# Four gate units of the merge stage placed between the products of y's head norm

### Which function is being tuned?

```python
mu = jnp.mean(y, axis=-1, keepdims=True)
var = jnp.mean(jnp.square(y - mu), axis=-1, keepdims=True)
y = (y - mu) * lax.rsqrt(var + LN_X_EPS)
y = y.reshape(bsz, s, D_RWKV) * ln_x_w.astype(f32) + ln_x_b.astype(f32)
...
y = y + bonus.reshape(bsz, s, D_RWKV)
return y.astype(r.dtype) * g              # out_a;  g = sigmoid(gd) @ w_lora_g
...
merged = (jax.nn.sigmoid(ga + bg_a) * (out_a @ w_proj_a[i])
          + jax.nn.sigmoid(gb + bg_b) * (out_b @ w_proj_b[i]))
x = x + merged @ w_out_mix[i]
```

### What was edited?

The head norm of y is written out in a block of its own, which also makes the first four gate units (both gates of q = 0 and q = 1). Their sums stay in banks 2, 3, 6 and 7 until the merge reads them; y's own products use banks 0, 1, 4, 5, and the gate products of y take the banks of the variances after the Ln has read them. The units of the merge are fetched in another order, so that these four come first. The split of x into `act_hi` and `act_lo` is made in this block in place of the merge's. The merge stage is left with 20 units and written without hardware loops. So that x's split has room beside the recurrence's tensors, those are placed from the right end of SBUF; the memory tensor takes y's place and is loaded behind the merge's weights.

```diff
+EARLY_GATES = 4
+MERGE_ORDER = [1, 2, 4, 5, 0, 3] + list(range(6, 3 * C))
...
-        head_norm(y, block_avg[:], ln_eps[:, 0:1], center=True, products=gate_products, finish=finish_y)
+        y_banks, gate_banks = (0, 1, 4, 5), (2, 3, 6, 7)
...
+            def _(sp):
+                w.load_stage(sp, EARLY_GATES)
+            def _(pe):
+                def act_there(c):
+                    pe.wait_ge(pre_lo.sem, pre_lo.at(c + 1))
+                def gates(u):
+                    w.multiply(pe, None, u, None, psum[:, gate_banks[u], :], (act_hi, act_lo),
+                               before_chunk=None if u else act_there).then_inc(w.unit_done.sem, 1)
+                for j in range(4):
+                    nc.tensor.matmul(psum[:, y_banks[j], :], block_avg[:], y[:, j, :], start=True, stop=True).then_inc(gn_mean.sem, 1)
+                gates(0)
+                for j in range(4):
+                    pe.wait_ge(gn_square.sem, gn_square.at(j + 1))
+                    nc.tensor.matmul(psum[:, y_banks[j], :], block_avg[:], y_sq[:, j % 2, :], start=True, stop=True).then_inc(gn_var.sem, 1)
+                gates(1)
+                for j in range(4):
+                    cols = slice(j * P, (j + 1) * P)
+                    pe.wait_ge(gn_log.sem, gn_log.at(j + 1))
+                    nc.tensor.matmul(psum[:, y_banks[j], :], lora[:, 1, cols], R(G_), start=True, stop=False)
+                    nc.tensor.matmul(psum[:, y_banks[j], :], lora[0:32, 2, cols], rw[0:32, G_ + 1, 1:T + 1], start=False, stop=True).then_inc(gate_product.sem, 1)
+                gates(2)
+                gates(3)
+            def _(act):
...
+                for c in range(5):
+                    act_hi_step(c)
+                square(0)
+                act_hi_step(5)
+                square(1)
+                act_hi_step(6)
+                act_hi_step(7)
+                w.hi_step(act, None, w.AHEAD, None)
+                square(2)
+                square(3)
+                w.hi_step(act, None, 1 + w.AHEAD, None)
...   (Ln of the four variances, Exp of the four logs)
+                for u in range(2, EARLY_GATES):
+                    w.hi_step(act, None, u + w.AHEAD, None)
+            def _(dve):
...
+                act_lo_step(0)
+                for j in range(4):
+                    centre(j)
+                    act_lo_step(j + 1)
+                for c in range(5, C):
+                    act_lo_step(c)
+                w.lo_step(dve, None, w.AHEAD, None)
+                w.lo_step(dve, None, 1 + w.AHEAD, None)
...   (y times rstd; scale and shift; lo_step 2; add bonus; times gate; lo_step 3)
...
             def _(sp):
-                sp.dma_start(mem_sb[:, :, :], mem_t).then_inc(mem_loaded.sem, 16)
-                w.load_stage(sp, 3 * C)
+                w.load_stage(sp, 3 * C - EARLY_GATES)
+                sp.wait_ge(pre_lo.sem, pre_lo.at(len(operands)))
+                sp.dma_start(mem_sb, mem_t).then_inc(mem_loaded.sem, 16)
             def _(pe):
-                with pe.Fori(0, C // turn) as i:
-                    for q in range(turn):
+                for q in range(C):
+                    if q >= 2:
+                        pe.wait_ge(merged_f.sem, q - 1)
...
-                        for g in range(2):
+                    for g in units_of(q)[1:]:      # range(1) for q < 2, range(3) behind
```

More of the change, by code:

```diff
@@ L191, in fresh, with sb @@
             return name if uses[name] == 1 else f"{name}_{uses[name]}"
-        def sb(name, shape, dt=F32, c=None):
+        def sb(name, shape, dt=F32, c=None, side="left"):
             name = fresh(name)
-            return (c or ctx).enter_context(nc.sbuf_tensor(name, shape, dt))
+            return (c or ctx).enter_context(nc.sbuf_tensor(name, shape, dt, side=side))
         def sig(name):
             return Signal(ctx, nc, name)
-        weights = Weights(ctx, nc, units, {names.index("u_conv"): CONV_ORDER})
+        weights = Weights(ctx, nc, units, {names.index("u_conv"): CONV_ORDER, names.index("u_merge"): MERGE_ORDER})
         gates_dram = nc.dram_tensor("gates_dram", [GBLOCKS, P, N_KEYS * GT], F32).ap()
@@ L1655, in build_program @@
         y = sb("rwkv_out", [P, 4, T], F32)
-        conv_out = sb("conv_out", [P, 4, T], F32)
+        tail_stack = ExitStack()
+        ctx.enter_context(tail_stack)
+        conv_out = sb("conv_out", [P, 4, T], F32, tail_stack)
+        acts_stack = ExitStack()
+        tail_stack.enter_context(acts_stack)
+        act_hi = sb("act_hi", [P, C, T], F32R, acts_stack)
+        act_lo = sb("act_lo", [P, C, T], F32R, acts_stack)
         rwkv_stack = ExitStack()
         ctx.enter_context(rwkv_stack)
-        rw = sb("rwkv_projections", [P, RWKV_SLABS, T + 1], F32, rwkv_stack)
@@ L1661, in build_program @@
-        vecs = sb("rwkv_vectors_sb", [P, 64], F32, rwkv_stack)
+        rw = sb("rwkv_projections", [P, RWKV_SLABS, T + 1], F32, rwkv_stack, "right")
+        vecs = sb("rwkv_vectors_sb", [P, 64], F32, rwkv_stack, "right")
         mu, kkv, kav, rkv, a0v, lnw, lnb = vecs[:, 0:15], vecs[:, 16:20], vecs[:, 20:24], vecs[:, 24:28], vecs[:, 28:32], vecs[:, 32:36], vecs[:, 36:40]
-        block_ones = sb("block_ones", [P, P], F32, rwkv_stack)
-        block_avg = sb("block_average", [P, P], F32, rwkv_stack)
@@ L1665, in build_program @@
[L1665 to L1673, removed]
@@ L1674, in build_program @@
-        act_lo = sb("act_lo", [P, C, T], F32R, acts_stack)
-        w0_row = sb("rwkv_w0", [1, T], F32, acts_stack)
-        sum_masks = sb("decay_sum_masks", [P, 2, P], F32, acts_stack)
+        block_ones = sb("block_ones", [P, P], F32, rwkv_stack, "right")
+        block_avg = sb("block_average", [P, P], F32, rwkv_stack, "right")
+        lora = sb("rwkv_lora", [P, 3, T], F32, rwkv_stack, "right")
+        ln_eps = sb("rwkv_eps", [P, 1], F32, rwkv_stack, "right")
+        mid_decay = sb("mid_decay", [P, 2, 4, TT], F32, rwkv_stack, "right")
@@ L1677, in build_program @@
+        kk = sb("rwkv_kk", [P, 4, T], F32, rwkv_stack, "right")
+        bb = sb("rwkv_b", [P, 4, T], F32, rwkv_stack, "right")
+        bonus = sb("rwkv_bonus", [P, 4, T], F32, rwkv_stack, "right")
+        prep_stack = ExitStack()
+        rwkv_stack.enter_context(prep_stack)
+        w0_row = sb("rwkv_w0", [1, T], F32, prep_stack, "right")
+        sum_masks = sb("decay_sum_masks", [P, 2, P], F32, prep_stack, "right")
         rwkv_loaded = sig("rwkv_loaded")
@@ L2005, in build_program @@
             s.base += 4
+        prep_stack.close()
         acts_stack.close()
@@ L2423, in build_program @@
         gate_product, out_step = sig("rwkv_gate_ready"), sig("rwkv_out_step")
[L2425 to L2441, removed]
@@ L2442, in build_program, with act_hi_step, square, act_lo_step @@
-        head_norm(y, block_avg[:], ln_eps[:, 0:1], center=True, products=gate_products, finish=finish_y)
+        act_hi = sb("act_hi", [P, C, T], F32R, tail_stack)
+        act_lo = sb("act_lo", [P, C, T], F32R, tail_stack)
+        y_banks, gate_banks = (0, 1, 4, 5), (2, 3, 6, 7)
+        with ExitStack() as local, nc.Block() as block:
+            y_sq = sb("y_squares", [P, 2, T], F32, local)
+            y_rstd = sb("y_rstd", [P, 4, T], F32, local)
+            w = weights
+            @block.sync
+            def _(sp):
+                w.load_stage(sp, EARLY_GATES)
+            @block.tensor
+            def _(pe):
[18 more added lines that the diff above has]
+                gates(3)
+            @block.scalar
+            def _(act):
+                def act_hi_step(c):
+                    nc.scalar.activation(act_hi[:, c, :], x[:, c, :], ACT.Copy, scale=gains[:, 3, c:c + 1]).then_inc(pre_hi.sem, 1)
+                def square(j):
+                    act.wait_ge(gn_centred.sem, gn_centred.at(j + 1))
+                    if j >= 2:
+                        act.wait_ge(gn_var.sem, gn_var.at(j - 1))
+                    nc.scalar.activation(y_sq[:, j % 2, :], y[:, j, :], ACT.Square).then_inc(gn_square.sem, 1)
+                for c in range(5):
[10 more added lines that the diff above has]
+                for j in range(4):
+                    act.wait_ge(gn_var.sem, gn_var.at(j + 1))
+                    nc.scalar.activation(y_rstd[:, j, :], psum[:, y_banks[j], :], ACT.Ln, bias=ln_eps[:, 0:1], scale=1.0).then_inc(gn_log.sem, 1)
+                for j in range(4):
+                    act.wait_ge(gn_log.sem, gn_log.at(j + 1))
+                    nc.scalar.activation(y_rstd[:, j, :], y_rstd[:, j, :], ACT.Exp, scale=-0.5).then_inc(gn_rstd.sem, 1)
+                for u in range(2, EARLY_GATES):
+                    w.hi_step(act, None, u + w.AHEAD, None)
+            @block.vector
+            def _(dve):
+                def act_lo_step(c):
+                    dve.wait_ge(pre_hi.sem, pre_hi.at(c + 1))
+                    nc.vector.scalar_tensor_tensor(act_lo[:, c, :], x[:, c, :], gains[:, 3, c:c + 1], act_hi[:, c, :].bitcast(F32),
```

(114 more changed lines are left out.)

### What did one profiled run look like?

How to read it: one execution, slowest core, us unless ns; L and a number is a source line. 1 busy time by engine, 2 the same in 40 slices (tenths; PEclk the granted TensorE clock), 3 DMA queues, 4 the chain that set the end, 5 groups by cost and what they waited for, 6 DMA issues and landing times. The chain is left out here.

```text
span 3136.8 us, 42849 instructions
## 1 busy us (share of the span) xinstructions
PE 2993.3 (95%) x15804; PEld 2383.2 (76%) x15804; DVE 1710.7 (55%) x3032; ACT 1074.7 (34%) x1544; POOL 421.4 (13%) x281
## 2 busy tenths in 40 slices
PE   8997999999999999999999999899998989999998
PEld 6645778878878888788888888677876778678886
DVE  4663479979935565444444444567445444444444
ACT  3334323234434333222233332423224333432222
POOL 0100034454432331000000000020310000000000
PEclk9998999999999999999999999999998999999999
DMA  3201323445555554333333323221002233122222
GB/s 135 85 26 54 113 96 125 140 169 216 215 189 206 207 198 149 114 121 120 120 127 120 120 94 113 85 94 61 9 2 88 87 110 105 54 82 86 95 94 72
DMA packets 107055, 352.89 MB, mean 112 GB/s; under 512 B 11681, under 2 KB 12705, under 8 KB 105410
## 3 DMA queue, kind: packets, MB, share of 16 engines
q1 hardware_dynamic: 106946, 351.42, 32.9%
HBM read 298.95 MB, written 52.43 MB: 112 GB/s over the span
## 5 line engine op out<-in xcount | busy, mean ns | idle before, releaser
L140 ACT ACTIVATE weights_hi<-weights_raw 128x1024 fp32r<-128x1024 f32 x459 | 478.6, 1053 | 717.3 <-PE psum L157 391.4
L148 DVE TENSOR_TENSOR weights_lo<-weights_raw,weights_hi 128x1024 fp32r<-128x1024 f32 x399 | 504.9, 1272 | 93.0 <-ACT weights_hi L140 91.8
L171 PE MATMUL psum<-act_hi,weights_hi 128*128 128x512 f32 x1272 | 506.0, 398 | 16.9 <-DVE act_lo L293 9.2
L157 PE MATMUL psum<-inner_hi,weights_hi 128*128 128x512 f32 x1280 | 506.5, 396 | 2.1 <-DVE inner_lo L1607 2.1
L157 PE MATMUL psum<-inner_lo,weights_hi 128*128 128x512 f32 x1280 | 505.6, 395 | 0.0
L157 PE MATMUL psum<-inner_hi,weights_lo 128*128 128x512 f32 x1280 | 505.6, 395 | 0.0
L171 PE MATMUL psum<-act_lo,weights_hi 128*128 128x512 f32 x1272 | 503.6, 396 | 0.0
L171 PE MATMUL psum<-act_hi,weights_lo 128*128 128x512 f32 x1272 | 503.5, 396 | 0.0
L171 PEld LDWEIGHTS psum<-act_hi,weights_hi 128*128 128x128 f32 x1272 | 239.4, 188 | 80.3 <-issue 18.5
L157 PEld LDWEIGHTS psum<-inner_hi,weights_hi 128*128 128x128 f32 x1280 | 239.9, 187 | 64.1 <-DVE inner_lo L1607 4.2
L157 PEld LDWEIGHTS psum<-inner_hi,weights_lo 128*128 128x128 f32 x1280 | 239.9, 187 | 58.8
(11 more groups left out here) (380 smaller groups left out, 4333.2 us busy)
## 6 DMA issues: line engine op xcount, KB each, us to landing
weights_raw<-in_u_experts SPq DMA_DIRECT2D x256, 512.0 KB, 3.5
gates_dram<-gates_stage SPq DMA_DIRECT2D x8, 4096.0 KB, 12.2
gates_of_group<-gates_dram SPq DMA_DIRECT2D x16, 2048.0 KB, 11.9
weights_raw<-in_u_mlp SPq DMA_DIRECT2D x64, 512.0 KB, 3.3
ups_dram<-up_products SPq DMA_DIRECT2D x64, 256.0 KB, 2.2
up_group<-ups_dram SPq DMA_DIRECT2D x8, 2048.0 KB, 8.9
weights_raw<-in_u_in SPq DMA_DIRECT2D x24, 512.0 KB, 3.9
weights_raw<-in_u_merge SPq DMA_DIRECT2D x24, 512.0 KB, 3.3
```

Source lines behind the costliest of these rows:

```text
L140: self.nc.scalar.activation(self.hi[slot][:, :, :], self.raw[:, slot, :].rearrange("p (c n) -> p c n", c=C), ACT.Copy).then_inc(self.hi_re ...
L148: eng.tensor_tensor(self.lo[slot][:, :, :], self.raw[:, slot, :].rearrange("p (c n) -> p c n", c=C), self.hi[slot][:, :, :].bitcast(F32), ...
L157: mm = self.nc.tensor.matmul(out, w[slot][:, c, :], a[:, c, :], start=c == 0 and n == 0, stop=c == C - 1 and n == 2)
L171: mm = self.nc.tensor.matmul(out, w[slot][:, c, :], a[:, j, 0:tokens], start=first and n == 1, stop=last and n == 3 * len(chunks))
```

### What were the times without the change?

| | before |
|---|---|
| median of 3 runs | 3138.36 us |
| range of the runs | 3138.21 to 3138.57 us |
| profiled execution's own time | 3138.59 us |
| its span | 3136.8 us |
| TensorE matmul busy | 2993.3 us (95%) |
| VectorE busy | 1710.7 us (55%) |
| ScalarE busy | 1074.7 us (34%) |
| GpSimd busy | 421.4 us (13%) |
| mean granted TensorE clock | 0.983 |

### What did the forecast say?

TensorE was taken to bound the kernel on both sides of the head norm, but not in it. Of 18 us to be had, 4 were given back, leaving 14 us gained: 3124.5 us, range 3120.5 to 3130.0.

### What happened to the run time?

| | before | after |
|---|---|---|
| median | 3138.57 us (11 runs) | 3129.83 us (11 runs) |
| profiled execution's own time | 3138.59 us | 3128.05 us |
| its span | 3136.8 us | 3126.3 us |
| TensorE matmul busy | 2993.3 us | 2995.9 us |
| mean granted TensorE clock | 0.983 | 0.985 |

That is 8.7 us between the medians. The two profiled executions are 10.5 us apart. One of the 11 executions of the kernel before took 5288.14 us; it is counted in the median and left out of the ratio.

What follows compares the result with a forecast made beforehand.

Steps and rivals of the forecast that it cites:

- TensorE bounds the stretch on both sides, and its idle and its slow clock behind the variances are the price to be had: Head norm to merge: 15.4 us of TensorE idle and about 2.5 us of slow clock, so 18 us can be had.
- y's chain is hidden under the gate units: Head norm: the chain of y should end near 2368 us, the gates near 2378.5, so y is hidden.
- The first gate unit goes at the pace of x's split and two squares come late, 1 us together; the end of the block leaves 1.9 us idle: Head norm: unit 0 at some 6 us, not 5.5, and late squares, 1 us together; 1.9 us idle at the end.
- The half clock's 2.5 us all come back: Start of the merge: some 5.5 us ran at granted clock 0.50, costing about 2.5 us, counted in the 18 us.
- A wait of 1 us ahead of the third output chunk, for banks to come free: Merge: 11 us of matmuls for two q, nearly 12 us for their sums before q = 2: about 1 us lost.
- Room in SBUF changes no duration: Placement in SBUF, whole kernel: claimed to change no duration, so no time was counted for it.
- The merge without hardware loops could be fed more slowly: Merge, rival: 480 matmuls a fifth longer than 0.23 us, 22 us lost against 14 gained, 3146 us; slower had chance 0.03.

### Why was the prediction right on the gain and wrong on the placement?

The main cause of the measured 8.7 us is that TensorE no longer idles while ScalarE and VectorE finish y: its idle ahead of the merge fell from 15.43 to 1.80 us. From the first mean to the output projection that makes 14.5 us. What the change moved in SBUF gave a part of it back, in stages that the change does not touch.

- *TensorE bounds the stretch on both sides, and its idle and its slow clock behind the variances are the price to be had.* Right. With the same placement in both kernels (and all large operands at 0 modulo 128 bytes) the new schedule gave 16.8 us, 3086.27 to 3069.43; from the first mean to the output projection it was 169.6 against 154.0 us.
- *y's chain is hidden under the gate units.* Right. VectorE's last pass over y ended at 2373.85 us of the span, and TensorE worked on gates until 2383.3.
- *The first gate unit goes at the pace of x's split and two squares come late, 1 us together; the end of the block leaves 1.9 us idle.* About right. The first unit took 6.36 us up to the variances, where 24 matmuls of 0.2333 us are 5.6, and the idle was 1.80.
- *The half clock's 2.5 us all come back.* Half wrong in the profiled execution. Before, 11 matmuls of the merge's start went at 1.2 GHz (0.43 us each); after, 7 did, a microsecond behind a gap of 1.8 us. This gave 0.8 us and not 2.5. In the changed kernel with 32 bytes ahead of x's split, with 32 bytes behind `eps_ap`, and with `eps_ap` at the right, none did behind the same gap, and all of it came back.
- *A wait of 1 us ahead of the third output chunk, for banks to come free.* It didn't come. From the first mean to the end of the merge's matmuls TensorE idled for 0.13 us in the first gate unit and 1.80 ahead of the merge, and nowhere else. VectorE had the first merged chunk at 2396.1, before the matmuls of the first two chunks ended at 2398.
- *Room in SBUF changes no duration.* This is the step that failed. x's split (its hi and lo parts, which the products of the recurrence's branch read) moved from 0 to 32 modulo 128 bytes, and the 648 matmuls of 512 columns that read it ahead of the norm went from 0.2267 to 0.2333 us, a price of 4.3 us by those rates. The head norm started 5.3 us later, of which 0.7 were there before the first of them. The placement alone, with the old schedule, took 1.0011 times the time of before (1.0001 to 1.0021), and its norm started 7.2 us late. From the first of these matmuls to the last it was 183.6 us before, 188.5 in the change, and 183.6 again in the change with `eps_ap` moved to the right end of SBUF, which puts the large operands at 0 modulo 128. Moving the operands of all stages in the changed kernel shows the same effect large: 3095.53 us at 64 modulo 128, and 3069.43 us at 0, against 3129.83 at 32.
- *The merge without hardware loops could be fed more slowly.* It wasn't: 0.2333 us a matmul there in both kernels.

So the forecast of 3124.5 us was 5.3 us too low, and the measured 3129.83 lies 0.2 us inside the upper end of the range, 3130.0. That it lies inside is luck: the range had no term for a loss ahead of the norm. By the traces: 14.5 gained in the stretch, 5.3 lost ahead, 1.4 gained behind, which with rounding is 10.5 us. The last is no effect of the change that a run here shows. Neither is a part of the loss ahead: there the clock was at 1.2 GHz for some eight matmuls more near 2120 us. It was so in the kernel with the placement alone too, but not with the same placement and `eps_ap` at the right. Such stretches at the half clock differ between kernels, and the kernel before itself ran between 3138.3 and 3147.3 us over 20 runs. The 4.3 us could therefore not be told from nothing by moving x's split alone (3142.57 us with before shifted, 3140.68 unshifted; 3129.07 with the changed kernel's split moved from 32 to 64 modulo 128, 3129.83 unmoved); it rests on the rate, and on the two kernels that moved all operands.

Why the rate follows the placement stays open. Every edit that moved the operands moved the tensors behind them as well, and with all operands at 64 modulo 128 the same two tensors were read at 0.2289 us a matmul in the early gate units and at 0.2333 in the merge.

### What carries over to other kernels?

Work that depends on nothing in a serial chain is worth the idle of the busiest engine that it fills, here 13.6 of 15.43 us; count the idle and look what of it returns at the block's end. Where a change moves tensors, compare the start addresses too, and read the number of matmuls in a stretch where TensorE is busy throughout, in both traces. One tensor of 4 bytes ahead of the large operands cost this kernel 60 us (3129.83 against 3069.43), more than the change it was found by.

### What did the hardware show that was not expected?

TensorE's rate on a moving operand of 128 x 512 four-byte values changed with the placement in SBUF: 0.2333 us where the operands start at 32 modulo 128 bytes, 0.2289 at 64, 0.2267 at 0 (859, 875 and 884 matmuls in the same 200 us). One stage didn't follow at 64 modulo 128, the merge, which stayed at 0.2333 although it reads the tensors that the early gate units read at 0.2289; at 0 it went at 0.2267 as well. So the start of the moving operand is not the whole rule, and what lies behind it in SBUF was moved with it in every run. Other residues weren't tried, and the weights of these products stayed where they were in all of these kernels.

The Trainium skill, "TensorE: Matmul & The Clock Gate", under "Step-by-step: what each phase is for", gives 216 ns for matmuls of 512 columns back to back. The best here is 227 ns, at 0 modulo 128, and the kernel as it was had 233. The Trainium skill, "SBUF — State Buffer", under "Operand start alignment", requires a multiple of the element size, and says of this that it "is about legality, not speed"; the runs here agree that the two are separate things, as all three residues are legal, and the kernels at 32 and at 0 modulo 128 are 60 us apart.
